# Latent attention rebuilt inside a 512-token two-block transformer kernel

**Profiler page.** One profiled execution on the slowest core, in us unless ns is written; L12 is line 12 of the kernel. 1 busy time (PEld: TensorE's weight loads), 2 busy tenths in 40 slices (PEclk: granted clock), 3 DMA queues, 4 the chain that ended last, 5 costly groups with the idle time before them and its releaser, 6 DMA issues.

```text
span 2929.2 us, 34087 instructions
## 1 busy us (share of the span) xinstructions
PE 2843.8 (97%) x12734; PEld 2310.3 (79%) x12734; DVE 1494.0 (51%) x1433; ACT 1061.7 (36%) x1195; POOL 562.3 (19%) x404
## 2 busy tenths in 40 slices
PE   8999889999999999999987999999999999999999
PEld 6977667988888888888733788888888888888887
DVE  5777756456654354343566544434444345544432
ACT  3333553343443244332245344422433221243321
POOL 1124023022101220052222401022100221410000
PEclk9999789999999999999977999999999999999999
DMA  4212122412223322323300122232222223322222
GB/s 157 87 66 93 41 101 87 144 58 101 89 97 101 105 96 100 100 101 104 107 14 29 58 101 88 98 104 97 100 100 100 101 101 101 100 87 100 100 101 86
DMA packets 39962, 270.95 MB, mean 92 GB/s; under 512 B 4432, under 2 KB 4944, under 8 KB 8144
## 3 DMA queue, kind: packets, MB, share of 16 engines
q1 hardware_dynamic: 37152, 259.01, 25.9%
q10 hardware_dynamic: 2736, 10.90, 1.1%
HBM read 265.70 MB, written 4.19 MB: 92 GB/s over the span
## 4 chain that ended last, share of the span: by engine, by line
PE 93%; DVE 3%; ACT 2%; issue 1%; POOL 1%; DMA 1%; ACTq 0%; DVEq 0%; POOLq 0%; SPq 0%
PE ps L1788 29%; PE ps L1790 29%; PE ps L1789 29%; PE ps L1944 1%; PE ps L2217 1%; PE ps L2202 1%; PE ps L1966 0%; PE ps L2241 0%; DVE small L1495 0%; DVE w_lo L902 0%; ACT w_s L605 0%; PE ps L2017 0%; POOL sq L1665 0%; DMA mem_raw<-in_mem 0%; ACT w_s L614 0%
## 5 line engine op out<-in xcount | busy, mean ns | idle before, releaser
L430 ACT ACTIVATE w_hi<-stage 128x2048 fp32r<-128x2048 f32 x241 | 462.0, 1917 | 1389.6 <-PE ps L1790 1387.6
L1788 PE MATMUL ps<-x_hi,w_hi 128*128 128x512 f32 x2392 | 940.8, 393 | 12.2 <-DVE w_lo L977 12.2
L1790 PE MATMUL ps<-x_hi,w_lo 128*128 128x512 f32 x2392 | 932.0, 390 | 0.0
L1789 PE MATMUL ps<-x_lo,w_hi 128*128 128x512 f32 x2392 | 931.9, 390 | 0.0
L902 DVE TENSOR_TENSOR w_lo<-stage,w_hi 128x2048 fp32r<-128x2048 f32 x241 | 603.2, 2503 | 401.3 <-ACT w_hi L430 401.2
L1788 PEld LDWEIGHTS ps<-x_hi,w_hi 128*128 128x128 f32 x2392 | 449.9, 188 | 106.8 <-DVE x_lo L984 12.2
L1789 PEld LDWEIGHTS ps<-x_lo,w_hi 128*128 128x128 f32 x2392 | 450.0, 188 | 95.3 <-issue 3.1
L1790 PEld LDWEIGHTS ps<-x_hi,w_lo 128*128 128x128 f32 x2392 | 449.6, 188 | 94.0
L1788 PE MATMUL ps<-f_hi,w_hi 128*128 128x512 f32 x880 | 342.8, 390 | 0.0
L1790 PE MATMUL ps<-f_hi,w_lo 128*128 128x512 f32 x880 | 342.4, 389 | 0.0
L1789 PE MATMUL ps<-f_lo,w_hi 128*128 128x512 f32 x880 | 342.4, 389 | 0.0
(11 more groups left out here) (401 smaller groups left out, 2921.6 us busy)
## 6 DMA issues: line engine op xcount, KB each, us to landing
stage<-in_stream SPq DMA_DIRECT2D x242, 1024.0 KB, 4.9
h<-in_x SPq DMA_DIRECT2D x4, 512.0 KB, 7.4
spill<-late ACTq DMA_DIRECT2D x4, 512.0 KB, 2.6
h<-in_x ACTq DMA_DIRECT2D x2, 1024.0 KB, 5.0
out_x<-h SPq DMA_DIRECT2D x8, 256.0 KB, 5.9
stage<-in_stream SPq DMA_DIRECT2D x4, 256.0 KB, 8.1
late<-spill ACTq DMA_DIRECT2D x1, 1024.0 KB, 5.1
late_att<-spill ACTq DMA_DIRECT2D x1, 1024.0 KB, 7.2
```

The costliest lines, as they stand in the source:

```text
L430: act.activation(w_hi[slot][:, :], stage[slot][:, :], ACT.Copy).then_inc(hi_ready, 1)
L1788: pe.matmul(out_ap, wh, xh, start=first, stop=False)
L1789: pe.matmul(out_ap, wh, xl, start=False, stop=False)
L1790: return pe.matmul(out_ap, wl, xh, start=False, stop=last)
```

**Old kernel.**

| what | us |
| --- | --- |
| median of 3 runs (lowest, highest) | 2930.37 (2929.97, 2930.63) |
| the profiled execution | 2931.03, span 2929.2 |
| busy TensorE matmul | 2843.8 (97%) |
| busy VectorE | 1494.0 (51%) |
| busy ScalarE | 1061.7 (36%) |
| busy GpSimd | 562.3 (19%) |
| mean granted TensorE clock, share of full speed | 0.977 |

**Task.**

```python
z = hn @ w_in                                   # 512 x (512 pool + 384 q_lat + 256 kv_lat + 32 k_rope)
q = (rms_norm_2(q_lat, q_a_norm) @ w_q_up).reshape(b, s, 8, 96)
kv = (rms_norm_2(kv_lat, kv_a_norm) @ w_kv_up).reshape(b, s, 8, 64 + 64)
k_nope, v = jnp.split(kv, [64], axis=-1)
k = jnp.concatenate([k_nope, broadcast(k_rope)], axis=-1)
q, k = rms_norm_2(q, q_head_norm), rms_norm_2(k, k_head_norm)   # over the 96 of each head
q = jnp.concatenate([q[..., :64], rotary(q[..., 64:], cos, sin)], axis=-1)
k = jnp.concatenate([k[..., :64], rotary(k[..., 64:], cos, sin)], axis=-1)
sc = q @ k^T * 96 ** -0.5, masked to kpos <= qpos
attn = softmax(sc) @ v                          # 8 heads of 64
out = jnp.concatenate([pool_out, attn], axis=-1) @ w_out
```

**Modification.** The sum of squares of k is gathered during the projections, for all heads in one 8-row result; that of q is gathered token by token by one-column matmuls. The factor of q (with the score scale) is no longer multiplied into q: it is the scale of the exponential. The rotation becomes one product with a table of cosines and sines, over an extended axis of 128 (64 plain, 32 by cosine, 32 by sine with halves swapped in the weights); k has its rope part rotated once for all heads and copied to eight. The causal mask is added in PSUM by a matmul of the identity with the mask. The values' product gives tokens by features, is divided by the denominators while it leaves PSUM, and is turned back once for each pair of heads. The copy of the turned probabilities is shared by VectorE and ScalarE. GpSimd has no copies or products left here. The order of projections becomes k, v, q, pool. The weight chunks are packed anew for it. In the diff, functions that go are seen in the kernel above: both head_norms, head_sums, head_rows and the copies of q and v on GpSimd.

```diff
...
+            def square(n, src):
+                if n >= 2:
+                    act.wait_ge(hd_stat, n - 1)
+                act.activation(hd_q[n % 2][:, :], src, ACT.Square).then_inc(hd_sq, 1)
...
+            for i in range(4):
+                mla_done(act, i)
+                square(1 + i, ps[:, (t0 + i) % 4, :])
...
+            act.wait_ge(kr_sum, 1)
+            act.activation(k_h[MLA_NOPE:P, :, :], free(ps[MLA_NOPE:P, 5, :], 0, [[0, MLA_HEADS], [1, S]]), ACT.Copy).then_inc(kr_copied, 1)
+            act.wait_ge(hd_stat, 5)
+            act.activation(hd_r[0:8, :], ps[0:8, 4, :], ACT.Sqrt, bias=par[0:8, COL["eps"]:COL["eps"] + 1], scale=1.0 / MLA_QK).then_inc(hd_std, 1)
             split_hi((c0 + 7, 0))
...
+            for i in range(1, 8):
+                mla_done(act, 8 + i)
+                square(5 + i, ps[:, (t0 + 8 + i) % 4, :])
...
+            act.wait_ge(hd_stat, 13)
+            act.activation(rq, ps[:, 5, 0:4 * MLA_HEADS], ACT.Sqrt, bias=pc("eps_qk", 0)).then_inc(rq_std, 1)
             split_hi((c0 + 8, 0))
-            split_hi((c0 + 9, 0))
-            for g in range(4):
-                act.wait_ge(acc_evac, T0["mla"] + 16 + g + 1)
-                act.activation(cat_hi[0][:, g, :], u_p[:, g, PAD:PAD + S], ACT.Copy).then_inc(cat0_hi, 1)
...
+            def exponentials(v):
+                e = v % 2
                 act.wait_ge(la_max, 2 * v + 2)
                 for n in range(BLK):
                     b, c = CAUSAL_AT[n + 1]
                     w = (n + 1) * P
                     ins = act.activation(l_p[e][:, b, c:c + w], ps[:, 3 * e + b, c:c + w], ACT.Exp, bias=small[:, 4 * e + n:4 * e + n + 1],
-                                         scale=MLA_QK ** -0.5, accum_out=small[:, 8 + 4 * e + n:9 + 4 * e + n])
+                                         scale=rq[:, 4 * v + n:4 * v + n + 1], accum_out=small[:, 8 + 4 * e + n:9 + 4 * e + n])
                 ins.then_inc(la_exp, 1)
-            def divided(v, e):
-                act.wait_ge(la_den, v + 1)
-                act.wait_ge(la_exp, v + 1)
-                for n in range(BLK):
-                    b, c = CAUSAL_AT[n + 1]
-                    w = (n + 1) * P
-                    ins = act.activation(l_p[e][:, b, c:c + w], l_p[e][:, b, c:c + w], ACT.Copy, scale=small[:, 24 + 4 * e + n:25 + 4 * e + n])
-                ins.then_inc(la_p, 1)
-            def out_hi(it, e):
-                act.wait_ge(la_o, it * 2 + (e + 1))
-                act.activation(row(cat_hi[1], it)[64 * e:64 * e + 64], ps[64 * e:64 * e + 64, 6 + e, :], ACT.Copy).then_inc(la_hi, 1)
...
+            def turned(v):
+                e = v % 2
+                act.wait_ge(la_turned, v + 1)
+                act.activation(l_pT[e][:, 1, :], ps[:, 3 * e + 1, :], ACT.Copy).then_inc(la_pT_act, 1)
+            def out_hi(pair):
+                act.wait_ge(la_back, pair + 1)
+                act.activation(cat_hi[1][:, pair, :], ps[:, 7, :], ACT.Copy).then_inc(la_hi, 1)
+            exponentials(0)
+            for g in range(4):
+                act.wait_ge(acc_evac, T0["mla"] + 16 + g + 1)
+                act.activation(cat_hi[0][:, g, :], u_p[:, g, PAD:PAD + S], ACT.Copy).then_inc(cat0_hi, 1)
+            exponentials(1)
+            split_hi((c0 + 9, 0))
+            for v in range(MLA_HEADS):
+                turned(v)
+                if v and v % 2 == 0:
+                    out_hi(v // 2 - 1)
+                if v + 2 < MLA_HEADS:
+                    exponentials(v + 2)
+            out_hi(3)
...
+                    ins = dve.scalar_tensor_tensor(q_h[:, i - 8, :], src, pc("q_head", 0), rope[:, :], ALU.mult, ALU.mult)
...
+            def key_normed(v):
+                dve.wait_ge(la_spread, v + 1)
+                if v == 0:
+                    dve.wait_ge(kr_copied, 1)
+                dve.scalar_tensor_tensor(k_h[:, v, :], k_h[:, v, :], pc("k_head", 0), ps[:, 6 + v % 2, :], ALU.mult, ALU.mult).then_inc(la_norm, 1)
...
-                wide = free(ps[:, 3 * e, :], 3 * P, [[3 * P, 3], [1, P]])
-                dve.tensor_tensor(wide, wide, free(causal, 0, [[0, 3], [1, P]]), ALU.add)
-                one = ps[:, 3 * e + 1, 3 * P:4 * P]
-                dve.tensor_tensor(one, one, causal, ALU.add).then_inc(la_mask, 1)
-                dve.wait_ge(la_mask, v + 1)
...
+            dve.wait_ge(rq_std, 1)
+            dve.reciprocal(rq, rq).then_inc(rq_ready, 1)
+            split_lo((C0["mla"] + 3, 0))
...
+                dve.scalar_tensor_tensor(nm, mx, -1.0, rq[:, 4 * v:4 * v + 4], ALU.mult, ALU.mult).then_inc(la_max, 1)
...
-                dve.tensor_copy(l_pT[e][:, 0:2, :], ps[:, 3 * e:3 * e + 2, :])
+                dve.tensor_copy(l_pT[e][:, 0, :], ps[:, 3 * e, :])
...
+            def out_divided(v):
+                e, half = v % 2, MLA_V * (v % 2)
+                _, _, _, rd = cols(e)
+                dve.wait_ge(la_o, v + 1)
+                dve.wait_ge(la_den, v + 1)
+                dve.tensor_tensor(o_t[v // 2 % 2][:, :, half:half + MLA_V], ps[:, 6, :].rearrange("p (a n) -> p a n", a=BLK)[:, :, half:half + MLA_V],
+                                  free(rd, 0, [[1, BLK], [0, MLA_V]]), ALU.mult).then_inc(la_ot, 1)
+            def out_lo(pair):
+                dve.wait_ge(la_hi, pair + 1)
+                dve.tensor_tensor(cat_lo[1][:, pair, :], ps[:, 7, :], cat_hi[1][:, pair, :].bitcast(F32), ALU.subtract).then_inc(cat1_ready, 1)
+            dve.wait_ge(rq_ready, 1)
+            maxima(0)
+            for g in range(4):
+                dve.wait_ge(cat0_hi, g + 1)
+                dve.tensor_tensor(cat_lo[0][:, g, :], u_p[:, g, PAD:PAD + S], cat_hi[0][:, g, :].bitcast(F32), ALU.subtract).then_inc(cat0_ready, 1)
+            maxima(1)
+            split_lo((C0["mla"] + 4, 0))
+            for v in range(MLA_HEADS):
+                denominators(v)
+                turned(v)
+                if v:
+                    out_divided(v - 1)
+                if v and v % 2 == 0:
+                    out_lo(v // 2 - 1)
+                if v + 2 < MLA_HEADS:
+                    maxima(v + 2)
+            out_divided(MLA_HEADS - 1)
+            out_lo(3)
...
+            def square_sum(n):
+                pe.wait_ge(hd_sq, n + 1)
+                if n < 5:
+                    lhs = sel[:, 16:24] if n == 0 else sel[:, 8 - 2 * n:16 - 2 * n]
+                    mm = pe.matmul(ps[0:8, 4, :], lhs, hd_q[n % 2][:, :], start=(n == 0), stop=(n == 4))
+                else:
+                    if n == 5:
+                        pe.wait_ge(kr_copied, 1)
+                    for b in range(BLK):
+                        at = BLK * (n - 5) + b
+                        mm = pe.matmul(ps[:, 5, at:at + 1], hd_q[n % 2][0:MLA_QK, b * P:(b + 1) * P], ones[0:MLA_QK, 0:1], start=True, stop=True)
+                mm.then_inc(hd_stat, 1)
...
+            def spread(v):
+                if v == 0:
+                    pe.wait_ge(hd_rsplit, 1)
+                    pe.wait_ge(mla_const, 2)
+                else:
+                    pe.wait_ge(la_norm, max(v - 1, 1))
+                own = free(ident_r[0:8, :], v, [[0, P]])
+                out_ap = ps[:, 6 + v % 2, :]
+                pe.matmul(out_ap, own, hd_rhi[0:8, :], start=True, stop=False)
+                pe.matmul(out_ap, own, hd_rlo[0:8, :], start=False, stop=True).then_inc(la_spread, 1)
+            for i in range(2):
                 mla_out(i)
-            pe.wait_ge(rope2_landed, 64)
-            head_sums(0)
-            head_sums(1)
+            for i in range(2, 6):
+                mla_out(i)
+                square_sum(i - 1)
+            for i in range(6, 9):
+                mla_out(i)
+            for i in range(1, 8):
+                mla_out(8 + i)
+                square_sum(4 + i)
+                for v in SPREAD_AT.get(i, []):
+                    spread(v)
+            square_sum(12)
             for i in range(16, 20):
                 mla_out(i)
-            head_norms(0, q_h)
-            head_norms(1, k_h)
-            pe.wait_ge(la_rot, 16)
+            pe.wait_ge(la_norm, MLA_HEADS)
             pe.wait_ge(acc_evac, T0["a_out"])
-            def scores(v, e, reused=True):
-                pe.wait_ge(la_q, v + 1)
-                if reused:
+            def scores(v):
+                e = v % 2
+                if v >= 2:
                     pe.wait_ge(la_pT, v - 1)
+                    pe.wait_ge(la_pT_act, v - 1)
                 for n in range(BLK):
                     b, at_col = CAUSAL_AT[n + 1]
                     w = (n + 1) * P
-                    mm = pe.matmul(ps[:, 3 * e + b, at_col:at_col + w], q_c[e][0:MLA_QK, n * P:(n + 1) * P], row(k_h, v)[0:MLA_QK, 0:w],
-                                   start=True, stop=True)
+                    pe.matmul(ps[:, 3 * e + b, at_col:at_col + w], q_h[:, v, n * P:(n + 1) * P], k_h[:, v, 0:w], start=True, stop=False)
```

(202 more changed lines are left out.)

288 lines of the change are left out of this document (83 added, 205 removed).

**Effect.** The kernel needs nearly the same time, 0.38% less.

| kernel | median us | lowest to highest, runs | ratio to before, 95% interval |
| --- | --- | --- | --- |
| before | 2930.63 | 2929.97 to 2934.25, 7 | |
| changed | 2920.07 | 2918.28 to 2922.53, 7 | 0.9962 (0.995 to 0.9974) |
| changed, run once more, unedited | 2913.02 | 2907.74 to 2920.69, 4 | 0.9949 (0.9931 to 0.9968) |

The forecast was 2883 us, with a range from 2867 to 2899. The changed kernel is faster, but its gain is 10.6 us where 47 were forecast. In its second set of runs (last row) it also scatters over 13 us, more than the kernel before; the experiments tie that to the clock.

The account below looks back on a forecast made before the run. TensorE was taken to bound most of the kernel, chains of small steps the latent attention; 58 + 3 - 9 - 3 - 6 + 7 = 50, less stalls 47 us gained, so 2883 us, range 2867 to 2899.

Parts of the forecast that it names:

- The norms among the projections: Latent attention: norms placed between projections leave TensorE about 22 us of work instead of 80.6, a gain of 58.
- earlier latents: Ahead of the heads: the latents of k are ready earlier, a gain of 2 or 3 us more.
- the few us of stalls: Interleaved projections: a few us of stalls, taking the summed gain from 50 to 47 us.
- some 3 of waits: Norms among the projections: waits of some 3 us, counted within TensorE's remaining 22 us.
- VectorE and GpSimd: Entry into the heads: VectorE still splits two chunks (4.91 us) and the pool's tiles, now between evacuations, maxima and exponentials.
- The clock: Entry into the heads: TensorE is little busy there, so its clock may drop, minus 3 us.
- The entry into the heads: Up to the end of the third head's scores: 32 us where it was 23, minus 9.
- The period of a head: Heads: scores wait for ScalarE's late copy, so a period of about 8.3 us instead of 7.23, minus 6 over five heads.
- The end: Behind the heads: the division before the turn and the wait behind it fall away, plus 7 us.
- The way to a slower kernel: Half clock from 1450 us to the last head: projections and sums 46 us more, heads 34, about 2963 us; slower: 0.02.

**Why the prediction was wrong.**

The prediction said faster, and that held. It missed the size: 2883 us with 2899 as the upper bound, against 2920.07. The main cause is that the projections meant to keep TensorE fed at full clock did not. GpSimd held VectorE up, so TensorE idled 9.4 us, and later, among two kinds of thin matmuls, its clock was at half for about 30 us. With both causes removed the first scores came 105.1 us after the norm sum ahead of the stage; in the changed kernel it was 129.4, and 163.4 before. The rest of the miss lies in the heads and behind them, which lost 22.0 us where about 7 were forecast (9 and 3 for the entry, of which some 4 lie ahead of the first scores, 6 for the heads, and 7 won back at the end). A kernel with four edits to the changed one (GpSimd's sums late, VectorE copying the turned probabilities alone, the output products held back, and the spreads over all 128 rows, which leaves the norm of k out) took 2878.31 us. That this is near 2883 does not confirm the sum: it has repairs in the heads and at the end that the forecast did not have.

- **The norms among the projections.** The forecast put 22 us of work in place of 80.6, and 2 to 3 us more for earlier latents; with the entry as measured (7.2 us to the first scores instead of 2.9) that is about 56 us at the first scores, or 53 less the few us of stalls. Measured: 34.0. The accounting of work was right, since 58.3 appear with the idle time and the fall of the clock both removed. The step that failed is the assumption that TensorE would be fed and at full clock, with only "some 3 of waits" and a few us of stalls, and no drop of the clock there. Measured in its place: 9.4 us of waiting for VectorE, and 10.9 to 14.3 us of lower clock.

- **VectorE and GpSimd.** The forecast gave VectorE its old durations. In the kernel before, VectorE's weight split was under way when GpSimd began the running sums of the pool mixer, and GpSimd waited (5.21 us for its first sum, which takes 3.60 after the change); the low parts of the latents were done by then. In the new order the split waits 1.31 us for ScalarE's rounding of the chunk, so GpSimd starts first, 0.85 us ahead, and the low parts of three latents come behind the split, beside GpSimd's next sums: the split takes 4.90 us instead of 2.29 and the three subtractions 7.20 instead of 1.89. The key tiles leave PSUM that much later. With GpSimd's start delayed until those low parts were written, TensorE idled 1.47 us instead of 9.4, and the kernel took 2905.7 us. This agrees with the Trainium skill, "SBUF — State Buffer", section "Who interferes with whom": a VectorE instruction with two inputs from SBUF contends with a GpSimd instruction that reads SBUF, while one with at most one such input does not, outside VectorE's modes that use two ports. VectorE's copies out of PSUM stayed at 0.68 to 0.69 us beside the same sums.

- **The clock.** The forecast lowered it only for the entry into the heads. In the changed kernel it fell at 1493 us with TensorE busy (its last gap, 0.84 us, lay 6 us back, and the two variants whose clock stayed up have that gap too), and stayed down until 1523. An execution of the very same kernel in which it was at half for only twice 3.4 us had its first scores 10.9 us earlier, and an execution with the spreads of the key factors taken over all 128 rows instead of 8, whose clock stayed up, 14.3 us earlier. With those spreads, or with the one-column sums of q's squares made one dense matmul, the clock stayed up from 1474 to at least 1510 us, and the highest of four runs was 2904.55 and 2908.80 us, where four runs of the unedited kernel reached 2920.69. (Both variants leave a norm out, of k and of q.) With the idle time removed and both thin kinds kept, it fell all the same, for 37 us. The kernel before had given the warning: from 1510 to 1520 us TensorE was busy for 9.64 of 10 us, at half clock. The Trainium skill, "TensorE: Matmul & The Clock Gate", section "What's actually happening", says that the clock has two levels, that it depends on how busy TensorE was recently, and that the number of matmuls run at the lower level before it rises varies between runs of one kernel. The two levels and the scatter agree with it; but here the record was full (10.00 of 10 us from 1490 on) when the clock fell, so the busy share did not tell it.

- **The entry into the heads.** Forecast 32 us from the last sum of squares to the end of the third head's scores. Measured: 34.0 (1520.41 to 1554.37), with the clock at half in most of it, for which 3 us more had been set aside. The mechanism held.

- **The period of a head.** Forecast: 8.3 us instead of 6.9 to 7.2, since ScalarE copies a head's probabilities only after the exponentials of the next. Measured: 7.9 at full clock and 9.5 to 9.6 where it dips, over five heads 44.1 us instead of 34.6, so minus 9.5 instead of minus 6. The mechanism was right: with VectorE copying alone the five take 33.1 us and the kernel 2900.62. The step that failed is that the clock was taken as full in the heads: TensorE idles up to 1.8 us per head for the late copy, in three of the five heads the clock dips during the scores that follow, and without the late copy it does not. The exponentials also cost 2.51 us instead of the 2.15 taken from the row before.

- **The end.** Forecast: plus 7 us, because the division and the wait behind it fall away. Measured: from the last head's scores to the end of the stage 72.2 us instead of 66.1, minus 6.1. I had taken the scores at 1606.99 for the last head's; those begin at 1613.84, and the supposed wait was one head's period. TensorE had already been busy there with the output projection. The new order in fact added a wait: it spends the second chunk's products before the first chunk is finished, so 3.0 us of the third chunk's split are uncovered. Holding them back brought heads and output projection from 143.0 to 138.7 us. With that order, VectorE's copies and GpSimd's sums late, the end took 66.0 us, as before the change: taking the division out was worth nothing there.

- **The way to a slower kernel** was sought in the right place, the clock, but as half speed from 1450 us to the last head (2963 us). It came for part of the projections and for parts of some heads only.

**What to carry to other kernels.**

When work is moved between engines, check which elementwise operations of VectorE with two SBUF inputs now start while GpSimd is at work; with GpSimd started 4 us later TensorE idled 7.9 us less here. A full record of TensorE is not yet a full clock: here small reductions and few-row broadcasts between large matmuls went with a long stretch of half clock in some executions, which shows as a scatter of 13 us for one kernel. Read the granted clock beside the busy time. For a loop over two buffers, walk each engine's program order: a short copy placed behind the next head's exponentials puts those into the period.

**What the runs showed of the hardware.**

- TensorE's granted clock fell from full to half (2.4 to 1.2 GHz) while its record was full, among projections mixed with one-column sums and 8-row spreads. Either kind alone did not do it in the traces taken. Why the clock comes back after 3.4 us in one execution and after 30 in another is not shown.
- VectorE's operations with two SBUF inputs and GpSimd's sums did not overlap but followed each other: the split, begun 0.85 us after a sum, ended 2.2 us after that sum's end, and took 2.29 us when alone; in the kernel before, the sum, begun 0.53 us after a split of 2.29 us, took 5.21 us instead of 3.60.
- An exponential with its scale read per row takes longer than with a constant: 0.46 instead of 0.37 us for 128 columns and 0.78 instead of 0.69 for 512. The Trainium skill, "ScalarE: Activation LUTs", section "What ACT_TABLE_LOAD costs", states about 93 ns for each such operand; the trace agrees with 90.
